# A hybrid attention layer: the first head pair's queries and keys doubled in DRAM and loaded over all partitions

### What does this kernel compute?

```python
def project(h, w_in, b_gate, b_forget):
    z = jnp.einsum('btd,dc->btc', h, w_in)
    q_n, k_c, v_c, k_s, v_s, k_w, v_w, g, q_f, k_f, v_f, f = jnp.split(z, splits, axis=-1)
...
def attend_block(...):
    lc = jnp.einsum('bqgrd,bcgd->bgrqc', qg, kc) * scale + t5_bias_2d(dist_c, rel_bias)      # compressed blocks
    o_c = jnp.einsum('bgrqc,bcgd->bqgrd', masked_softmax(lc, dist_c >= 0), vc)
...
    ls = jnp.einsum('bqgrd,bgqmd->bgrqm', qg, ks_sel) * scale + bias_s                       # selected blocks
    lw = jnp.einsum('bqgrd,bkgd->bgrqk', qg, kw) * scale + t5_bias_2d(dist_w, rel_bias)      # window of 512
...
    decay = jnp.transpose(cq, (0, 2, 1))[..., None] - jnp.transpose(ck, (0, 2, 1))[:, :, None, :]
    lf = jnp.einsum('bqhd,bkhd->bhqk', q_f, kf) * scale + decay                              # forgetting attention
    o_f = jnp.einsum('bhqk,bkhd->bqhd', masked_softmax(lf, k_pos <= t_pos), vf)
...
def finish_layer(x, o_n, o_f, ...):
    x = x + rms_norm(concat(rms_norm(o_n, g_n), rms_norm(o_f, g_f)) @ w_o, g_post_mix)
    hf = rms_norm(x, g_pre_ffn)
    return x + rms_norm((silu(hf @ w_gate) * (hf @ w_up)) @ w_down, g_post_ffn)
```

### What does the change do?

Five DRAM tensors hold each of the first pair's queries (sparse and forgetting) and keys (selected, window, forgetting) twice, laid out as 128 rows by two heads. GpSimd issues ten DRAM-to-DRAM copies of 512 KB that fill them, while the compression runs. The first pair's loads are then one transfer of 1 MB over all 128 partitions for each tile in place of four transfers of 256 KB or two of 512 KB. The loads of the forgetting tiles (q_fox, k_fox, decay, v_fox), issued before at the end of stage B's block, are issued at the head of stage C's. The loads of the later pairs stay as they are.

```diff
--- before.py
+++ after.py
@@ -97,6 +97,12 @@
 
 PLAN, NZ, NTURN, NAT_STORED = projection_plan()
 TILE = {l["name"]: l["n0"] for l in PLAN}
+DOUBLED = {"q_nsa": TILE["q_n"], "k_slc": TILE["nsa_kv"] + 2, "k_win": TILE["win_kv"], "q_fox": TILE["q_f"], "k_fox": TILE["fox_kv"]}
+
+
+def doubled(env, name):
+
+    return env["z2"][list(DOUBLED).index(name)].rearrange("e c d t -> (c d) e t")
 
 
 def program(nc, a, o, c):
@@ -116,6 +122,7 @@
 
 
         zT = nc.dram_tensor("zT", (NZ, P, N), F32).ap()
+        z2 = nc.dram_tensor("z2", (len(DOUBLED), 2, 2, DH, T), F32).ap()
         vw_nat = nc.dram_tensor("vw_nat", (T, P), F32).ap()
         negck = nc.dram_tensor("negck", (H, T), F32).ap()
         gfT = nc.dram_tensor("gfT", (GF, N), F32).ap()
@@ -140,6 +147,7 @@
             q_nsa, k_slc, k_win, v_slc, v_win, k_cmp, v_cmp = query_tiles(nc, early)
         q_loaded = [sem(f"c_q_loaded{hp}") for hp in range(2)]
         kv_loaded = sem("c_kv_loaded")
+        z2_stored = sem("b_z2_stored")
         with ExitStack() as early:
             ahead = ahead_tiles(nc, early)
         with ExitStack() as early:
@@ -989,7 +997,8 @@
                         fill(f)
                 PE.wait(sp, ("s_fox_new", RN - 1))
                 load_tables(sp, env, c)
-                load_queries(sp, env, 0, env["kv_loaded"])
+                sp.wait_ge(env["z2_stored"], 32 * len(DOUBLED))
+                sp.dma_start(env["q_nsa"][:, 1], doubled(env, "q_nsa")).then_inc(env["kv_loaded"], 16)
                 sp.wait_ge(cmp_stored, 32)
                 sp.wait_ge(filled, 2)
                 for half in range(2):
@@ -997,9 +1006,6 @@
                     sp.dma_start(k_cmp[part, :, 0:NC], kc_dram.rearrange("(g d) n -> d g n", g=G)).then_inc(env["kv_loaded"], 16)
                     sp.dma_start(v_cmp[half * DH:half * DH + NC, half, :], vc_dram).then_inc(env["kv_loaded"], 16)
                 load_shared(sp, env, nsa_kv_prompt)
-                PE.wait(sp, ("use_v", RN - 1, 3))
-                load_fox_keys(sp, env, 0, env["fox_loaded"][0])
-                load_fox_rest(sp, env, fox_kv_prompt, 0)
 
             @block.gpsimd
             def _(pool):
@@ -1032,6 +1038,9 @@
                         pool.dma_start(v_new[q * TS:(q + 1) * TS, r, P:2 * P],
                                        win_kv_sample[0, r * SEQ4 + q, WIN - TS:WIN, 1].rearrange("t g d -> t (g d)")).then_inc(v_new_loaded, 16)
                     pool.dma_start(v_new[:, r, 2 * P:2 * P + 512], fox_kv_sample[0, four, :, 1].rearrange("s t h d -> (s t) (h d)")).then_inc(v_new_loaded, 16)
+                for n, tile in enumerate(DOUBLED.values()):
+                    for copy in range(2):
+                        pool.dma_start(env["z2"][n, :, copy], zT[tile].rearrange("(e d) n -> e d n", d=DH)[:, :, 0:T]).then_inc(env["z2_stored"], 16)
                 read_four(1)
                 DVE.wait(pool, ("ev", ("kc", 1)))
                 pool.dma_start(kc_dram, kc[:, 8 * NC:9 * NC]).then_inc(cmp_stored, 16)
@@ -1729,12 +1738,9 @@
 
 def load_shared(sp, env, nsa_kv_prompt):
 
-    rows = env["zT"].rearrange("n p t -> (n p) t")
     done = env["kv_loaded"]
-    for half in range(2):
-        part = slice(half * DH, (half + 1) * DH)
-        sp.dma_start(env["k_slc"][part, :, :], rows[(TILE["nsa_kv"] + 2) * P:(TILE["nsa_kv"] + 3) * P, 0:T].rearrange("(g d) t -> d g t", g=G)).then_inc(done, 16)
-        sp.dma_start(env["k_win"][part, :, :], rows[TILE["win_kv"] * P:(TILE["win_kv"] + 1) * P, 0:T].rearrange("(g d) t -> d g t", g=G)).then_inc(done, 16)
+    for name in ("k_slc", "k_win"):
+        sp.dma_start(env[name][:, :, :], doubled(env, name)).then_inc(done, 16)
     sp.dma_start(env["v_slc"].rearrange("p t g d -> p t (g d)"), nsa_kv_prompt[0, 0, :, 3].rearrange("(t p) g d -> p t (g d)", p=P)).then_inc(done, 16)
     sp.dma_start(env["v_win"].rearrange("p t g d -> p t (g d)"), env["vw_nat"].rearrange("(t p) x -> p t x", p=P)).then_inc(done, 16)
 
@@ -1761,7 +1767,7 @@
 
 def fox_loads(hp):
 
-    return 176 * (hp // 2 + 1)
+    return 176 * (hp // 2 + 1) - (0 if hp % 2 else 96)
 
 
 def load_tables(sp, env, c):
@@ -1874,6 +1880,9 @@
         with nc.Block() as block:
             @block.sync
             def _(sp):
+                for name in ("q_fox", "k_fox"):
+                    sp.dma_start(low[name][:, 0], doubled(env, name)).then_inc(fox_loaded[0], 16)
+                load_fox_rest(sp, env, fox_kv_prompt, 0)
                 sp.wait_ge(env["nsa_out_stored"], NSA_OUT * RN)
                 sp.wait_ge(env["fox_out_stored"], FOX_OUT * (RN - 1))
                 sp.wait_ge(env["fox_out_last"], FOX_OUT)
@@ -1902,7 +1911,7 @@
                     if kind == "cmp":
                         if e == 0:
                             if hp == 0:
-                                pe.wait_ge(kv_loaded, 224)
+                                pe.wait_ge(kv_loaded, 144)
                             else:
                                 pe.wait_ge(q_loaded[hp % 2], 64 * ((hp + 1) // 2))
                         for j in range(4):
```

### What does the profiler show before the change?

The page is one execution under the profiler, slowest core; times in us unless marked ns, Lnnn a source line. Parts: engine busy times, 40 slices in busy tenths (PEclk is TensorE's granted clock), DMA queues, the critical chain, the costliest instruction groups (busy, mean ns, idle before and its releaser), DMA issues. The chain is left out here.

```text
span 1880.1 us, 35731 instructions
## 1 busy us (share of the span) xinstructions
PE 1757.4 (93%) x13749; PEld 1553.6 (83%) x13749; DVE 1038.7 (55%) x1987; ACT 690.6 (37%) x1363; POOL 254.8 (14%) x565
## 2 busy tenths in 40 slices
PE   7889999799894998989898999999999999999998
PEld 6889999676672676667676879999999999999998
DVE  4423333123353677777776558766566665665665
ACT  4201000222231665656566553133333332344343
POOL 3000006320501223223222000000000000000000
PEclk9989999999996999999898999999999999999999
DMA  5433956644999404040200233123222224331112
GB/s 139 167 94 116 235 152 125 182 148 166 310 319 239 99 2 102 2 102 2 91 2 35 79 104 104 60 66 118 76 69 87 73 69 152 130 124 59 46 40 104
DMA packets 143984, 206.34 MB, mean 110 GB/s; under 512 B 23689, under 2 KB 101944, under 8 KB 143762
## 3 DMA queue, kind: packets, MB, share of 16 engines
q1 hardware_dynamic: 113938, 143.37, 24.8%
q0 software_dynamic: 16480, 52.41, 9.2%
q10 hardware_dynamic: 13408, 8.42, 2.1%
HBM read 163.11 MB, written 45.20 MB: 111 GB/s over the span
## 5 line engine op out<-in xcount | busy, mean ns | idle before, releaser
L2014 ACT ACTIVATE probs<-psum,neg_max 128x640 f32<-128x640 f32 (+7 forms) x192 | 138.2, 720 | 117.9 <-DVE neg_max L2151 114.3
L183 PE MATMUL psum<-x_hi,w_hi 128*128 128x352 f32 x528 | 172.6, 327 | 9.4 <-DVE w_lo L631 5.0
L183 PE MATMUL psum<-h_parts,down_hi 128*128 128x352 f32 x528 | 171.6, 325 | 6.0 <-DVE h_parts L3130 4.3
L184 PE MATMUL psum<-x_lo,w_hi 128*128 128x352 f32 x528 | 172.1, 326 | 0.0
L185 PE MATMUL psum<-x_hi,w_lo 128*128 128x352 f32 x528 | 171.9, 326 | 0.0
L184 PE MATMUL psum<-h_parts,down_hi 128*128 128x352 f32 x528 | 170.5, 323 | 0.0
L185 PE MATMUL psum<-h_parts,down_lo 128*128 128x352 f32 x528 | 170.5, 323 | 0.0
L183 PE MATMUL psum<-hf_hi,op_hi 128*128 128x264 f32 x576 | 163.5, 284 | 0.6 <-DVE silu L3111 0.6
L185 PE MATMUL psum<-hf_hi,op_lo 128*128 128x264 f32 x576 | 163.5, 284 | 0.0
L184 PE MATMUL psum<-hf_lo,op_hi 128*128 128x264 f32 x576 | 163.3, 284 | 0.0
L1936 PE MATMUL psum<-ident,probs 128*128 128x128 f32 x848 | 140.6, 291 | 0.7 <-ACT probsT L2024 0.6
(11 more groups left out here) (432 smaller groups left out, 4172.8 us busy)
## 6 DMA issues: line engine op xcount, KB each, us to landing
fox_ring<-in_cache_fox_kv SPq DMA_DIRECT2D x128, 256.0 KB, 5.4
zT<-z_stage SPq DMA_DIRECT2D x22, 528.0 KB, 2.9
w_ring<-in_w_in POOLq DMA_DIRECT2D x22, 512.0 KB, 5.1
down_ring<-in_w_ffn_down SPq DMA_DIRECT2D x44, 256.0 KB, 2.7
raw<-in_w_ffn_gate SPq DMA_DIRECT2D x9, 1024.0 KB, 7.9
raw<-in_w_ffn_up SPq DMA_DIRECT2D x9, 1024.0 KB, 5.4
h_dram<-stage POOLq DMA_DIRECT2D x8, 1056.0 KB, 6.0
nsa_page<-in_cache_nsa_kv POOLq DMA_DIRECT2D x64, 128.0 KB, 6.2
```

Source lines behind the costliest of these rows:

```text
L183: nc.tensor.matmul(dst, w_hi, x_hi, start=start, stop=False, skip_group_check=onto)
L184: nc.tensor.matmul(dst, w_hi, x_lo, start=False, stop=False, skip_group_check=onto)
L2014: nc.scalar.activation(probs[:, u % 4, 0:n], slot_of(u), ACT.Exp, bias=neg_max[:, u % 4:u % 4 + 1], scale=1.0, accum_out=denom[:, m % 2, a ...
```

### How long did it take before?

| | before |
|---|---|
| median of the timed runs | 1884.47 us (1884.07 to 1886.97) |
| the profiled execution | 1881.88 us, span 1880.1 us |
| PE busy | 1757.4 us (93%) |
| DVE busy | 1038.7 us (55%) |
| ACT busy | 690.6 us (37%) |
| POOL busy | 254.8 us (14%) |
| mean granted clock of TensorE | 0.97 |
| DMA | 206.34 MB, mean 110 GB/s |

### What did the forecast say?

The prediction took the seam to be bounded first by a barrier, then by the forgetting tiles' transfer. It summed 1884.5 - 8.5 + 4 = 1880 us, leaning to 1879.5, range 1869 to 1891.

### What happened to the run time?

The edit hardly moved the run time (+0.25%).

| | before | after |
|---|---|---|
| median | 1885.2 us (20 runs: 19 from 1880.09 to 1891.62, one of 4302.79) | 1888.81 us (20 runs, 1885.7 to 1894.19) |
| the profiled execution | 1881.88 us | 1888.55 us |
| ratio after / before | | 1.0025, 95% interval 1.0016 to 1.0034 |
| span of the profiled execution | 1880.1 us | 1886.9 us |
| PE busy | 1757.4 us | 1760.7 us |

The changed kernel is slower by about a quarter of a per cent, 4.7 us by the ratio. The prediction had 1879.5 us, faster.

A forecast was written before the change was run, and what follows sets the result against it.

The forecast's parts named there:

- a gain of 8.5 us at the seam: Between sampled part and prompt's attention: TensorE starts near 590 us and reaches the forgetting scores near 603, gaining about 8.5 us.
- a price of 4 us for the ten DRAM-to-DRAM copies: At the prompt's chunk load: queued copies add 3 to 9 us of waiting, likeliest 4, shifting all that follows.
- a slight lean downwards: On the total: part of the copies may hide, so 1879.5 us was forecast instead of 1880.
- The strongest rival: Chunk load yields to 4 KB packets, landing 15 us late; all-partition loads gain nothing: about 1895 us; chance of slower 0.22.
- This step: At the seam: with key and decay loads moved from in front, the barrier falls at about 589 us; alone some 2 us.
- that step: At the seam's query and key loads: all partitions give 330 GB/s instead of 220; 3 MB take 9 us, not 14.
- the second limit: At the seam after the barrier: the forgetting tiles' arrival limits TensorE next, seen at 611.59 us before, forecast near 603.

### Why was the prediction wrong?

**The main cause: the copies hold up a load that TensorE waits for.** The prediction forecast about 5 us less: a gain of 8.5 us at the seam between the sampled part and the prompt's attention, a price of 4 us for the ten DRAM-to-DRAM copies, and a slight lean downwards. The kernel took 4.7 us more (ratio 1.0025). Both terms failed. The one that decided the outcome is the price: its mechanism was named rightly, but its size was set too low. TensorE's wait for the prompt's chunk load grew from 2.05 to 12.22 us, 10.2 us, above the forecast's 3 to 9. The gain at the seam, 4.2 us by the traces, was half of its term, since the barrier, told below, took the rest; with a price of 4 us the kernel would still have come out even. The kernel before with only the ten copies added took 1895.8 us (ratio 1.0062, interval 1.0042 to 1.0083) and waited 12.54 us at that place. The changed kernel with the copies issued only after that load had landed and been used took 1879.1 us (ratio 0.9969, interval 0.9957 to 0.9982) and waited 2.21 us. The two ratios of the changed kernel, 1.0025 and 0.9969, are 0.56% apart, 10.6 us.

**Why 4 us was too little.** I reckoned that some 3 MB of copies would still be queued when the 1 MB load was issued, at 398.9 us, and that sharing the engines with them would add a few us. Two parts of this were off. The copies started slowly: in the 8.1 us since their first issue 0.79 MB had been moved, not 2.2, so 4.45 MB were left. And the load got past little of them: 3.74 MB of copies were moved before its last packet ended, 15.3 us after its issue, where it had needed 5.0 us alone. All 4.8 MB together ran at 313 GB/s, so the engines were not slow; the load was in when nearly everything queued ahead of it was. Its first packet started only 3.6 us after its issue, alone 1.1 us, for which the trace shows no reason. From there on the two queues' packets ran side by side, 4 KB ones of 177 ns and 1 KB ones of 47 ns. The Trainium skill, "DMA: Bandwidth & Descriptors", section "Queues, rings and completion order", says that each DMA engine takes turns between the queues at packet granularity. The trace agrees that they alternate: with the copies spread over all engines, 360 copy packets and 402 load packets started between 405 and 411 us, about one for one. The strongest rival that I had written down, that the load yields to the 4 KB packets and lands 15 us late while the faster loads gain nothing, was the nearer one for the copies (10.1 us late) and wrong for the loads; I had given its first half too small a weight.

**That the copies ran on few engines was a side matter.** Each copy had an outer dimension of 2 and left 14 x 64 packets of 4 bytes beside its 128 of 4 KB. The same skill page, section "Why a DMA increments its semaphore by 16 and not by 1", derives the number of engines from the slowest dimension, here 2; the packet counts agree with two engines. Written with 64 rows as the outer dimension, the small packets vanished and the slowest copy landed 16.3 us after its issue instead of 24.0, but the chunk load still took 14.2 us, with 2.97 MB of copies ahead of it that had all been moved before it was in, and the kernel was as slow within the noise (ratio 1.0023, interval 1.0011 to 1.0035).

**The seam gave 4.2 us, not 8.5.** The forecast let the barrier between the two parts fall when GpSimd's last small tensor copy ends and TensorE start near 590 us. This step failed too: it took GpSimd for ready at the end of that copy, 588.6 us in the kernel before, and left out the drain that each engine does at the barrier. GpSimd's took 6.77 us and ended 4.7 us after the copy, about the 4.3 us by which the gain fell short. In the kernel before it ended at 593.3 us, hidden behind SyncE, stuck in its queue until 597.4 us. In the changed kernel SyncE was free at 590.8 us and the drain lasted to 603.2 us; TensorE idled 9.53 us, before 13.76. When GpSimd's last small copies were given to VectorE, the idle time fell to 3.92 us and the ratio from 1.0025 to 0.9992.

**Loads over all partitions are faster: that step was right.** The forecast had 330 GB/s; the rate rose from 197 to 252 GB/s to 295 to 404. The sizes of the packets did not change: the 768 packets of 4 KB of the first query and key loads took 307 ns each on average with 64 partitions at a time, 180 ns over all 128. Nor does their source look like the reason: the ten copies read rows of the same tensor zT, into DRAM, in packets of 4 KB that took 177 ns. Loads over 64 partitions from the doubled tensor were not run. The last packet of the first loads ended 27.9 us after SyncE's issue of the bias table, which opens the seam's loads, in the kernel before and 19.8 us after it in the changed one. Where only these loads held TensorE back, it started 20.5 us after that issue, and with 64 partitions at a time 30.3 us. The Trainium skill, "SBUF — State Buffer", section "Door 1: The DMA port swizzle", has a transfer's rate depend on how many of the memory's ports its partitions reach; the trace agrees in direction.

**The forgetting tiles did not set the end of the seam.** The forecast made their arrival, near 603 us, the second limit. They came in at 617.5 us, 14 us after the barrier, since none of them may be issued in front of it and the DMA engines stood idle for 6 us. But TensorE's own work from the barrier to the forgetting scores takes 13.72 us in the kernel before and 13.95 us in the changed one, so their lateness cost at most 0.23 us.

**The move behind the barrier gives nothing once the loads are fast.** With the copies late and the forgetting loads in front of the barrier again, the kernel took 1879.1 us (ratio 0.9965), the same as with them behind it. SyncE was then ready at 588.0 us, before the drain's end at 594.4. With the move alone and loads over 64 partitions, the trace shows 13.20 us of idle time (before 13.76), ended by the landing of the first loads; the timed ratio, 0.9981 (0.9969 to 0.9992), is lower than that explains. In that profile the first loads came 1.3 us later than in the kernel before, which accounts for a part; the rest stays open.

### What carries over to other kernels?

Before bytes are put into idle DMA time, look for the next transfer that an engine on the critical path already waits for: here 5.2 MB were free when issued 16 us later and cost 10 us where they were put, because the load that TensorE waited for was in only when 3.7 of the 4.5 MB queued ahead of it had been moved. Count what is still queued at that load's issue, and price the wait as if all of it went first: 4.5 MB at the 313 GB/s measured here would be 14 us, an estimate that errs to the safe side of the 10 us seen. A barrier falls with the last engine's drain, not with its last instruction: read the DRAIN of every engine at the barrier's line before counting a gain from relieving one of them. A tile that is wanted twice in SBUF can be worth doubling in DRAM first, since a load over all partitions ran at 295 to 404 GB/s where loads of 64 partitions had 197 to 252, but it must be paid for where nobody waits.

### What did the runs show of the hardware that was not expected?

- GpSimd's drain at a barrier took 6.77 us where its last work was small copies (it ended 4.7 us after the last of them), and 9.35 us where its last work was the issue of eight stores (7.2 us after the last). VectorE's at the same barrier took 1.24 to 1.47 us. What GpSimd does in that time the trace doesn't show.
- A DRAM-to-DRAM copy from GpSimd's queue whose outer dimension is 2 left 896 packets of 4 bytes beside its 128 of 4 KB; with an outer dimension of 64 these 896 were gone.
- Spread over all engines, a 4 KB copy packet took 209 ns on average instead of 177, with the same median of 159 ns. Whether this took back a part of what the spreading gave was not tested.
- A 4 KB packet of a load took 307 ns into 64 partitions at a time and 180 ns into all 128.
- The chunk load's first packet started 1.1 us after its issue with the queues empty, 3.6 us with the copies ahead of it, and 4.3 us with the copies spread.
